# Dense expert gates: one-hot matmuls replaced by indirect DMA into a zeroed table

**Profiler page.** One profiled execution on the slowest core, in us unless ns is written; L12 is line 12 of the kernel. 1 busy time (PEld: TensorE's weight loads), 2 busy tenths in 40 slices (PEclk: granted clock), 3 DMA queues, 4 the chain that ended last, 5 costly groups with the idle time before them and its releaser, 6 DMA issues.

```text
span 2212.4 us, 32288 instructions
## 1 busy us (share of the span) xinstructions
PE 2127.7 (96%) x13760; PEld 1866.6 (84%) x13760; DVE 1475.1 (67%) x1847; ACT 828.9 (37%) x757; POOL 443.7 (20%) x348
## 2 busy tenths in 40 slices
PE   5799999999999999999999999999999999999996
PEld 0377788878999999999999999978888888888885
DVE  3336785553588787989895333446787777777667
ACT  0131452242333334454554333334344444343333
POOL 0000000000000000000000000075677776766000
PEclk8899999999999999999999999999999999999998
DMA  9987667767345555565666556587889888998751
GB/s 398 389 334 303 267 268 308 314 232 283 147 165 192 179 193 193 174 230 213 212 213 230 177 191 226 179 288 241 291 286 316 296 293 281 312 307 286 228 171 65
DMA packets 168000, 545.94 MB, mean 247 GB/s; under 512 B 29744, under 2 KB 79280, under 8 KB 129200
## 3 DMA queue, kind: packets, MB, share of 16 engines
q1 hardware_dynamic: 82288, 432.71, 54.8%
q10 hardware_dynamic: 72112, 75.83, 10.1%
q0 software_dynamic: 13456, 35.32, 4.4%
HBM read 503.66 MB, written 39.89 MB: 246 GB/s over the span
## 4 chain that ended last, share of the span: by engine, by line
PE 89%; DMA 6%; DVE 2%; ACT 1%; issue 1%; ACTq 0%; SPq 0%; DVEq 0%
PE ps L1571 16%; PE ps L1572 15%; PE ps L1577 15%; PE ps L1855 10%; PE ps L1856 10%; PE ps L1864 10%; DMA raw<-in_w_stream_dram 3%; PE ps L1611 3%; PE ps L1803 2%; PE ps L1651 2%; DMA x<-in_w_stream_dram 2%; PE ps L1652 2%; PE ps L1658 2%; ACT w_hi L1298 1%; DMA act_hi<-gelus 1%; DVE w_lo L678 1%
## 5 line engine op out<-in xcount | busy, mean ns | idle before, releaser
L678 DVE TENSOR_TENSOR w_lo<-raw,w_hi 128x2048 fp32r<-128x2048 f32 x308 | 705.0, 2289 | 396.6 <-ACT w_hi L1298 381.9
L1571 PE MATMUL ps<-act_hi,w_hi 128*128 128x288 f32 x2624 | 713.2, 300 | 1.1 <-ACT w_hi L1298 1.1
L1298 ACT ACTIVATE w_hi<-raw 128x2048 fp32r<-128x2048 f32 x308 | 588.5, 1911 | 321.7 <-DMA raw<-in_w_stream_dram 121.4
L1572 PE MATMUL ps<-act_lo,w_hi 128*128 128x288 f32 x2624 | 706.7, 296 | 0.0
L647 POOL DMA_INDIRECT rows<-in_w_stream_dram,csil x256 | 380.6, 1487 | 757.5 <-DVE gw_lo L1173 595.6
L1571 PEld LDWEIGHTS ps<-act_hi,w_hi 128*128 128x128 f32 x2624 | 494.9, 189 | 21.2 <-issue 20.9
L1572 PEld LDWEIGHTS ps<-act_lo,w_hi 128*128 128x128 f32 x2624 | 494.4, 188 | 0.3
L1855 PE MATMUL ps<-w_hi,gw_pl 128*128 128x512 f32 x1024 | 408.2, 399 | 5.0 <-ACT w_hi L1298 4.9
L1856 PE MATMUL ps<-w_hi,gw_lo 128*128 128x512 f32 x1024 | 406.5, 397 | 0.0
L1577 PE MATMUL ps<-act_hi,w_lo 128*128 128x288 f32 x2624 | 375.2, 295 | 0.0
L1577 PEld LDWEIGHTS ps<-act_hi,w_lo 128*128 128x128 f32 x2624 | 357.2, 188 | 0.1
(11 more groups left out here) (221 smaller groups left out, 1449.8 us busy)
## 6 DMA issues: line engine op xcount, KB each, us to landing
raw<-in_w_stream_dram SPq DMA_DIRECT2D x372, 1024.0 KB, 6.2
x<-in_w_stream_dram SPq DMA_DIRECT2D x32, 1024.0 KB, 7.8
gelus<-tail ACTq DMA_DIRECT2D x16, 1024.0 KB, 5.8
gates_dense<-mix ACTq DMA_DIRECT2D x16, 1024.0 KB, 8.1
act_lo<-gates_dense ACTq DMA_DIRECT2D x15, 1024.0 KB, 13.1
act_hi<-gelus ACTq DMA_DIRECT2D x15, 1024.0 KB, 16.1
mix<-in_w_stream_dram SPq DMA_DIRECT2D x4, 1024.0 KB, 8.8
rows<-in_w_stream_dram,csil POOLq DMA_INDIRECT x256, 6.6
```

The lines of the kernel that those rows point to most:

```text
L678: V.tensor_tensor(w_lo[:, s, :], raw_of(u), w_hi[:, s, :].bitcast(F), ALU.subtract).then_inc(lo_ready, 1)
L1298: nc.scalar.activation(w_hi[:, s, :], raw_of(u), ACT.Copy).then_inc(hi_ready, 1)
L1571: mm(bank(b, T), w_hi[:, s, w], act_hi[:, c, :], start=c == 0, stop=False)
L1572: n = mm(bank(b, T), w_hi[:, s, w], act_lo[:, c, :], start=False, stop=False)
```

**Old kernel.**

- time, median of 3 (range): 2211.73 us (2211.09 to 2213.39)
- profiled execution, its span: 2214.28 us, 2212.4 us
- PE (TensorE) busy: 2127.7 us, 96%
- DVE (VectorE) busy: 1475.1 us, 67%
- ACT (ScalarE) busy: 828.9 us, 37%
- POOL (GpSimd) busy: 443.7 us, 20%
- DMA: 545.94 MB, mean 247 GB/s
- chain that ended last: PE 89%, DMA 6%, DVE 2%, ACT 1%, issue 1%

**Reference program.**

```python
def peer(h, wq, keys, eu, ev):
    ...
    q = (hp @ wq).astype(jnp.float32).reshape(Tp, PEER_HEADS, 2, PEER_DHALF)
    s = jnp.einsum('thpd,hpnd->thpn', q, keys.astype(jnp.float32))
    s1, i1 = lax.top_k(s[:, :, 0], PEER_TOPK)
    s2, i2 = lax.top_k(s[:, :, 1], PEER_TOPK)
    cand = (s1[..., :, None] + s2[..., None, :]).reshape(Tp, PEER_HEADS, PEER_TOPK * PEER_TOPK)
    cidx = (i1[..., :, None] * PEER_NKEYS + i2[..., None, :]).reshape(Tp, PEER_HEADS, PEER_TOPK * PEER_TOPK)
    top, sel = lax.top_k(cand, PEER_TOPK)
    eidx = jnp.take_along_axis(cidx, sel, axis=-1)
    gates = jax.nn.softmax(top, axis=-1)
    ...
        act = jax.nn.gelu(jnp.einsum('td,ted->te', xb, eu[ib]))
        return jnp.einsum('te,ted->td', wb * act, ev[ib])
```

**Modification.** The table of gates becomes a flat array in DRAM of one float per cell, laid out by group of 8 tiles, with 32,768 cells more at its end to set duplicates aside. In the query stage SyncE writes zeros to it, 1 MB ahead of each of 16 weight loads. VectorE computes the cell of each of a token's 128 choices, adds up the gates of choices that share a cell, and gives later choices of a cell an address at the end. GpSimd writes the sums by 256 indirect DMAs, one number for each of 128 tokens. The sums of indices that GpSimd computed move to VectorE. The transposes, the ones-and-zeros matrices, their matmuls, the copies out of PSUM and the staged stores are gone. A group's gates are loaded in contiguous rows.

```diff
+            def clear_gates(g):
+
+                if g == 0:
+                    sp.wait_ge(zeros_ready, 1)
+                sp.dma_start(gates_dram[g].rearrange("p k t -> p (k t)").rearrange("p (a b) -> p a b", b=P),
+                             zeros[:, :].unsqueeze(1).to_broadcast([P, EG * TD // P, P])).then_inc(zero_out, 16)
+
+            clears = [u for u in ISSUES if u >= _q[2]][:NG]
             for u in ISSUES:
+                if u in clears:
+                    clear_gates(clears.index(u))
...
+            def scatter_gates(i, b):
+
+                pool.wait_ge(total_ready, i * NB8 + b + 1)
+                for s in range(8 * b, 8 * b + 8):
+                    pool.indirect_dma_start(out=gate_cells,
+                                            out_offset=bass.IndirectOffsetOnAxis(ap=cell[:, i, s:s + 1], axis=0),
+                                            in_=gate_of[:, i, s:s + 1], in_offset=None).then_inc(scattered[i], 16)
+
+            pool.wait_ge(zero_out, 16 * NG)
+            for i in range(TT - 1):
+                for b in range(NB8):
+                    scatter_gates(i, b)
...
-            def onehots(i):
-                s = i % 4
-
-                def col(j):
-                    return idT[:, j, BT * i:BT * i + BT].unsqueeze(2).to_broadcast([P, BT, P])
-                at_least(dve, gmm, 2 * (i - 3))
-                ch.done(V.tensor_tensor(one1[:, s], wide, col(0), ALU.is_equal))
-                hot = one2[:, s, 2 * BT:3 * BT]
-                link(V.tensor_tensor(hot, wide, col(1), ALU.is_equal))
-                for j in range(3):
-                    n = V.tensor_tensor(one2[:, s, j * BT:(j + 1) * BT], hot,
-                                        parts[:, j, BT * i:BT * i + BT].unsqueeze(2).to_broadcast([P, BT, P]), ALU.mult)
...
+            def shared_cells(i, b):
+
+                where, mine = eidx[:, :, :].rearrange("p h k -> p (h k)"), slice(8 * b, 8 * b + 8)
+                aside, earlier = bposf[:, :, :].rearrange("p h k -> p (h k)"), TOPK * (8 * b // TOPK)
+                seen, away = eint2[:, 0:8], eint2[:, 8:16]
+                at_least(dve, total_ready, i * NB8 + b)
+                link(V.tensor_tensor(same, where[:, mine].unsqueeze(2).to_broadcast([P, 8, P]),
+                                     where.unsqueeze(1).to_broadcast([P, 8, P]), ALU.is_equal))
+                if earlier:
+                    link(V.reduce_max(seen, same[:, :, 0:earlier], axis=AX.X))
+                    link(V.tensor_tensor(away, aside[:, mine], where[:, mine], ALU.subtract))
+                    link(V.tensor_tensor(away, away, seen, ALU.mult))
+                    link(V.tensor_tensor(away, away, where[:, mine], ALU.add))
+                ch.done(V.tensor_copy(cell[:, i, mine], away if earlier else where[:, mine]))
+                link(V.tensor_tensor(same, same, sel[:, 2, :].unsqueeze(1).to_broadcast([P, 8, P]), ALU.mult))
+                V.reduce_sum(gate_of[:, i, mine], same, axis=AX.X).then_inc(total_ready, 1)
...
+                    if i < TT - 1:
+                        dve.wait_ge(sel_ready, i + 1)
+                        for b in range(NB8):
+                            shared_cells(i, b)
+                            yield 4.4
...
-            def gate_rows(i):
...
                 if n == GATE0_AT - 3:
-                    for c in range(2):
-                        act.wait_ge(stage_out[c], 16 * (NCH // 2))
+                    for i in range(TT - 1):
+                        act.wait_ge(scattered[i], 16 * HEADS * TOPK)
                     act.wait_ge(gelu_out[0], 32)
                     load_gates(0)
...
-            def dense_gates(i):
-
-                pe.wait_ge(onehots_ready, i + 1)
-                for q in range(2):
-                    b = 2 * (i % 2) + q
-                    at_least(pe, gcopied, 2 * i + q - 3)
-                    for t in range(4):
-                        for j in range(3):
-                            n = mm(bank(4 + b, P, t * P), one1[:, i % 4, 4 * q + t, :], one2[:, i % 4, BT * j + 4 * q + t, :],
-                                   start=j == 0, stop=j == 2)
-                    n.then_inc(gmm, 1)
```

More of the change, by code:

```diff
@@ L83 @@
 NU = V0 + P
[L85 to L88, removed]
 ROUTE_US = 3.7
@@ L93 @@
 LOAD_AT = 2
+NB8 = P // 8
 SLOTS = NB * NS
@@ L317, in hybrid_step @@
         fold = sb("fold", [P, CPAD])
+        zeros = sb("zeros", [P, P])
         MIXN = 19456
@@ L329, in hybrid_step @@
         picked = [rows[:, 0:2048], rows[:, 2048:2 * 2048]]
-        gates0 = rows[:, 2048:2 * 2048].rearrange("p (c t) -> p c t", t=EG * TCH)
+        gates0 = rows[:, 2048:2 * 2048].rearrange("p (k t) -> p k t", t=TD)
         y_out = rows[:, 0:DC * T].rearrange("p (c t) -> p c t", t=T)
@@ L334, in hybrid_step @@
         gelq = tail[:, 0:DC * T].rearrange("p (k t) -> p k t", t=T)
+        spare = tail[:, DC * T:]
+        cell = spare[:, 0:2 * P].bitcast(I32).rearrange("p (i s) -> p i s", s=P)
+        gate_of = spare[:, 2 * P:4 * P].rearrange("p (i s) -> p i s", s=P)
+        same = spare[:, 4 * P:12 * P].rearrange("p (a b) -> p a b", b=P)
         ROUTEN = 2 * 2048 + 2 * TD + DC * T + 2 * EG * TD
-        gates_dram = nc.dram_tensor("gates_dense", (NCH, P, P, TCH), F, kind="Internal").ap()
+        gate_cells = nc.dram_tensor("gates_dense", (NG * P * EG * TD + P * TD, 1), F, kind="Internal").ap()
+        gates_dram = gate_cells[0:NG * P * EG * TD].rearrange("(g p k t) o -> g p k (t o)", p=P, k=EG, t=TD)
         ps = ctx.enter_context(nc.psum_tensor("ps", [P, 4096], F))
@@ L410, in hybrid_step @@
         gsum = view(carve(HEADS), HEADS)
-        idT_o = at[0]
         best = view(carve(P), HEADS, TOPK)
@@ L417, in hybrid_step @@
         eint2 = view(carve(P), P)
-        idT = view(idT_o, 3, TD)
-        assert at[0] <= ROUTEN and 3 * TD <= 6 * P
+        assert at[0] <= ROUTEN
         small = csil[:, :, :].rearrange("p k n -> p (k n)")
-        parts = small[:, 0:3 * TD // 2].bitcast(BF).rearrange("p (a b) -> p a b", b=TD)
-        picks = small[:, 3 * TD // 2:3 * TD // 2 + 4 * SLOTS].rearrange("p (a b) -> p a b", b=SLOTS)
+        picks = small[:, 0:4 * SLOTS].rearrange("p (a b) -> p a b", b=SLOTS)
         at_gelu, at_row = picks[:, 0].bitcast(I32), picks[:, 1].bitcast(I32)
@@ L425, in hybrid_step @@
         tok = soft[:, 0, 0:1]
+        token = soft[:, 1, 0:2]
         loose = keysT[0:NB * NS]
[L428 to L432, removed]
         gelu_dram = nc.dram_tensor("gelus", (NG, P, EG, TD), F, kind="Internal").ap()
@@ L445, in gates_of_group @@
             flat = act_lo[:, :, :].rearrange("p c t -> p (c t)").bitcast(F)
-            return gates0 if g == 0 else flat[:, g % 2 * EG * TD:(g % 2 + 1) * EG * TD].rearrange("p (c t) -> p c t", t=EG * TCH)
+            return gates0 if g == 0 else flat[:, g % 2 * EG * TD:(g % 2 + 1) * EG * TD].rearrange("p (k t) -> p k t", t=TD)
         raw_in = [sem(f"raw_in{i}") for i in range(RAW)]
@@ L485, in hybrid_step @@
         score_mm, score_copied, lists_ready = sem("score_mm"), sem("score_copied"), sem("lists_ready")
-        cidx_ready, cidx_used = sem("cidx_ready"), sem("cidx_used")
+        total_ready = sem("total_ready")
         dif_ready, exp_ready = sem("dif_ready"), sem("exp_ready")
@@ L491, in hybrid_step @@
         fold_mm, acc_ready, turned = sem("fold_mm"), sem("acc_ready"), sem("turned")
[L493 to L498, removed]
+        sel_ready = sem("sel_ready")
+        zeros_ready, zero_out = sem("zeros_ready"), sem("zero_out")
+        scattered = [sem("scattered0"), sem("scattered1")]
         gate_in = [sem("gate_in0"), sem("gate_in1")]
@@ L595, in _ @@
             nc.gpsimd.memset(epsc[:, :], EPS).then_inc(consts, 1)
+            nc.gpsimd.memset(zeros[:, :], 0.0).then_inc(zeros_ready, 1)
             nc.gpsimd.iota(iota[:, :], pattern=[[1, P]], base=0, channel_multiplier=0,
@@ L1023, in route @@
                     dve.wait_ge(packed, 64)
-                at_least(dve, cidx_ready, i * 9)
                 for n in range(2 * H):
@@ L1033, in route @@
                 yield 0.9
+                dve.wait_ge(lists_ready, i * 2 + 2)
+                o = 0
+                for a, n in PAIRS:
+                    ch.done(V.tensor_tensor(cidx[0:r, 0:H, o:o + n], topf[0:r, 0:H, 0, a:a + 1].to_broadcast([r, H, n]),
+                                            topf[0:r, 0:H, 1, 0:n], ALU.add))
+                    o += n
+                ch.done(V.tensor_tensor(cidx[0:r, 0:H, o:], topf[0:r, 0:H, 0, 8:TOPK],
+                                        topf[0:r, 0:H, 1, 0:1].to_broadcast([r, H, 8]), ALU.add))
+                yield 2.0
                 o = 0
@@ L1045, in route @@
                 link(V.tensor_copy(bposf[0:r, 0:H], bpos[0:r, 0:H].bitcast(U32)))
-                dve.wait_ge(cidx_ready, i * 9 + 9)
                 for h in range(0, H, 2):
@@ L1062, in route, with cells @@
                 link(V.tensor_scalar(e1, e1, P - 1, None, ALU.bitwise_and))
-                at_least(dve, selT_done, i)
```

(78 more changed lines are left out.)

**Outcome.** The kernel now needs 0.8% less time.

The changed kernel took 2195.89 us (median of 4 runs, 2192.03 to 2197.84) against 2211.9 us (4 runs, 2211.09 to 2213.39): a ratio of 0.992, 95% interval 0.9904 to 0.9936. It is faster by 16 us; 31 were forecast, with a range of 2157 to 2210.

What follows compares the result with a forecast made beforehand. The prediction took TensorE to set the pace in the expert stage, where the change acts. It summed 2212 - 54 (removed matmuls and transposes) + 23 (starving behind zeros) = 2181 us, and predicted 2180 us, 2157 to 2210.

Steps and rivals of the forecast that it cites:

- The gain from the removed matmuls: Expert stage: removing 768 ones-and-zeros matmuls and the transposes frees some 54 us of TensorE, all on the path.
- VectorE would just keep up: Expert stage: VectorE's blocks take about 4.7 us beside 2.7 us of weight splitting, one block every 7.5 us.
- GpSimd would end well ahead of ScalarE's wait: Expert stage: scatters at 1.39 us each; the second half ends near tile 89, before ScalarE waits at 113.
- The zeros would cost 64 us of all 16 engines: Query stage: 16 MB of zeros in 32,768 pieces of 512 bytes at 31 ns take 64 us of DMA.
- 21 would fall into idle DMA time: Query stage: sixteen weight loads last about 63 us of TensorE work, leaving 21 us of idle DMA for zeros.
- the four weight buffers would cover 20: Query stage: weights already loaded ahead in four buffers hide perhaps 20 us more of the zeros.
- TensorE starves for about 23: Query stage: TensorE waits about 23 us for weights queued behind the zeros, the only loss added on the path.
- The fallen clock as a cost of its own: Query stage: a lower TensorE clock during waits adding time; the prediction had no such term and gave no size.
- The rival: Query stage: at 50 ns a piece zeros take 102 us, the stage stretches about 61 us; chance of slower 0.09.

**Why the prediction was right in its direction and short in one term.**

The main cause of the measured outcome: removing the ones-and-zeros matmuls gave TensorE about 52 us, and the zeros that the scattered table needs took 31 to 35 us of it back, because they were written in 512-byte pieces on the queue of the weights in a stage whose DMA engines were already busy 0.68 of the time. With the zeros moved to the expert stage alone the kernel took 2160.98 us instead of 2195.89; with the zeros alone added to the kernel before it took 2244.26 us instead of 2213.14.

- **The gain from the removed matmuls was forecast at 54 us, all on the path.** Right. The expert stage went from 873.6 to 821.4 us, 52.2 less, and TensorE stayed full: 377 matmuls in 50 us during the scatters, the rate of a stretch without gate work.
- **VectorE would just keep up, and GpSimd would end well ahead of ScalarE's wait.** Right, but for one term without effect. VectorE was busy 95.77 of 100 us between 800 and 900 us, and over the stage TensorE waited 0.5 us for a low part. A scatter took 1.37 us of GpSimd (1.39 put down), but another 88.0 us passed between the 256 scatters, which the forecast left out although the gathers that it took the price from show the same (9.5 us for 32). So the last began at 1210.9 us, near tile 92 (89 put down) of the 113 allowed.
- **The zeros would cost 64 us of all 16 engines, at 31 ns for each of 32,768 pieces of 512 bytes.** Right within 5%: by the pace of the full queue 32.5 ns a piece, 67 us in all. That 31 came so near is in part luck: a straight line through the two packet sizes it was taken from (236 ns for 5.3 KB, 50 ns for 1.05 KB) gives 26. That the number of pieces and not the bytes sets it was tried: with the same 16 MB in 4 KB pieces at the same place the kernel took 2165.74 us, and the query stage, from its first copy to its last, 108.1 us instead of 133.4.
- **Of these 64 us, 21 would fall into idle DMA time and the four weight buffers would cover 20, so that TensorE starves for about 23.** This is the step that failed: the query stage grew by 31.7 us. (The first gelu came 33.5 us later, but the first query copy was 1.7 us later already, and with the zeros moved out of the stage it was 2.3 us later.) Of the 9 us that were missing, about 3 are the dearer piece; another 3 are the first query unit after the queue had cleared, which ran at a lower clock (9.15 us from 562.58 to 571.73, against 6.4); what is left, some 3 us, goes to the cover of the buffers, which was nearer 17 than 20 (the idle time of 21 is 20 by the share of 0.68 over 63 us, too little to matter). This last split is by subtraction and was not measured by itself. The reason I give for it, an argument only, is that the lead of the buffers is itself time in which loads run, at a DMA share of 0.68, so only part of it is free for anything else.
- **The fallen clock as a cost of its own.** It was not in the sum, and rightly, but for that one unit. While the zeros were written, the granted clock was 0.77 to 0.83, a mean of its levels of 1.2 and 2.4 GHz, among waits of up to 5.9 us. TensorE's waits came to 21.0 us there, and about 11 us of the longer stage are slower matmuls. With 38 matmuls put into each of seven waits the clock was 1.00 and the time 2195.98 us: while the queue set the pace here, slower matmuls only filled the waiting.
- **The rival, 2219 us if a piece cost 50 ns**, did not come: a piece cost 32.5 ns.

The last stage, 3.5 us shorter, was not forecast. TensorE's wait for the first unit of the second product fell from 4.9 to 2.4 us; the other microsecond was not followed up. The parts (52.2 less 33.5, and 3.5) add up to the 22.2 us between the two profiled spans. The medians differ by 16 us only: the profiled execution of the kernel before, 2214.28 us, lies 2.4 us above its median, that of the changed kernel 3.9 us below.

On the size of the pieces the Trainium skill, "DMA: Bandwidth & Descriptors", Specifications, puts the smallest transfer for line rate at 512 B. Here the measurement differs and decides: a queue full of loads and 512-byte pieces moved 314 GB/s, one of loads and 4 KB pieces 423 GB/s.

**What to carry to other kernels.**

A large fill that "nobody waits for" is on the path when it shares an in-order queue with loads that someone does wait for: price it by pieces, per engine, and put it where the windows of the trace show idle DMA time. Here a one-line move of the zeros into the expert stage (DMA share 0.55), one write to two loads, gave 52 us instead of 16, and 4 KB pieces alone, at the old place, gave 47. That a lead of buffers covers less than its length in time, where the queue is already busy for most of it, is argued here and not shown.

**What was not expected of the hardware.**

- SyncE itself was held: behind a write of 2,048 pieces the instruction that issues the next load lasted 5.8 to 6.4 us, behind one of 256 pieces 0.34 to 0.85 us, at the same bytes. The wait for a free buffer is not enough to explain it: of the eleven loads issued between 480 and 548 us ten got their buffer 1.0 to 3.8 us before the instruction ended, and the eleventh, at 487.54 us, had a buffer that was already free and lasted 5.92 us too. What SyncE waits for was not tried.
- 256 scatters of 128 single numbers, 350.6 us of GpSimd, left the DMA share of the expert stage at 0.55 to 0.57, against 0.53 in the stretch of the same trace after they had ended, and TensorE at its full rate.
